# A two-block decoder kernel: one ScalarE copy moved behind a cast, one pair of VectorE sums moved two chunks later, and four output stores put on one queue

**Profiler page.** The page is one execution under the profiler, slowest core; times in us unless marked ns, Lnnn a source line. Parts: engine busy times, 40 slices in busy tenths (PEclk is TensorE's granted clock), DMA queues, the critical chain, the costliest instruction groups (busy, mean ns, idle before and its releaser), DMA issues.

```text
span 2077.5 us, 35496 instructions
## 1 busy us (share of the span) xinstructions
PE 2048.7 (99%) x12396; PEld 1770.0 (85%) x12396; DVE 795.4 (38%) x1792; ACT 1081.8 (52%) x1871; POOL 1579.3 (76%) x668
## 2 busy tenths in 40 slices
PE   8999999999999999999999999999999999999998
PEld 7888998888888899888888888788888888878886
DVE  2223744222322374422242237632233225663223
ACT  5445544444544553544554457654555445755553
POOL 7888756888888875688878886378887887547886
PEclk9999999999999999999999999999999999999999
DMA  7555533555555553355555554455555555444553
GB/s 246 189 186 184 183 111 124 192 186 188 178 186 191 175 183 112 129 191 187 192 174 191 182 191 135 161 169 190 188 187 180 183 185 183 138 180 157 187 191 112
DMA packets 100852, 362.33 MB, mean 174 GB/s; under 512 B 11808, under 2 KB 12448, under 8 KB 100640
## 3 DMA queue, kind: packets, MB, share of 16 engines
q1 hardware_dynamic: 100048, 359.45, 52.3%
q10 hardware_dynamic: 720, 1.74, 0.2%
HBM read 360.10 MB, written 1.05 MB: 174 GB/s over the span
## 4 chain that ended last, share of the span: by engine, by line
PE 95%; DVE 2%; issue 1%; ACT 1%; DMA 1%; SPq 0%; DVEq 0%; ACTq 0%; POOLq 0%
PE twin L589 31%; PE twin L593 19%; PE twin L651 9%; PE twin L653 9%; PE twin L652 9%; PE twin L591 4%; PE twin L592 4%; PE twin L706 1%; PE twin L635 1%; PE twin L636 1%; PE twin L637 1%; PE twin L763 1%; PE twin L769 1%; PE twin L780 1%; PE twin L836 0%
## 5 line engine op out<-in xcount | busy, mean ns | idle before, releaser
L559 POOL TENSOR_TENSOR wlo<-raw,whi 128x1024 fp32r<-128x1024 f32 x664 | 1579.0, 2407 | 482.7 <-ACT whi L1255 482.3
L1255 ACT CAST whi<-raw 128x1024 fp32r<-128x1024 f32 x664 | 677.7, 1051 | 74.5 <-PE twin L593 37.4
L593 PE MATMUL twin<-turned,wlo 128*128 128x256 f32 x1952 | 550.1, 282 | 0.0
L589 PE MATMUL twin<-turned,whi 128*128 128x512 f32 x1344 | 480.2, 400 | 1.2 <-DVE turned L1633 1.2
L589 PE MATMUL twin<-early,whi 128*128 128x512 f32 x1344 | 479.9, 398 | 0.5
L593 PE MATMUL twin<-early,wlo 128*128 128x256 f32 x1536 | 431.7, 281 | 0.0
L1693 DVE TENSOR_TENSOR twin<-twin,mix 128x512 f32<-128x512 f32 x168 | 117.5, 699 | 757.8 <-ACT mix L1314 757.8
L593 PEld LDWEIGHTS twin<-turned,wlo 128*128 128x128 f32 x1952 | 371.2, 190 | 3.3
L1314 ACT COPY mix<-twin 128x512 f32<-128x512 f32 x168 | 98.6, 587 | 438.6 <-PE twin L593 438.6
L589 PEld LDWEIGHTS twin<-turned,whi 128*128 128x128 f32 x1344 | 253.0, 188 | 63.7 <-issue 1.6
L589 PEld LDWEIGHTS twin<-early,whi 128*128 128x128 f32 x1344 | 252.5, 188 | 63.9 <-issue 2.0
(11 more groups left out here) (284 smaller groups left out, 2091.5 us busy)
## 6 DMA issues: line engine op xcount, KB each, us to landing
raw<-in_w_dram SPq DMA_DIRECT2D x680, 512.0 KB, 3.3
con<-in_con_dram ACTq DMA_DIRECT2D x1, 1113.5 KB, 7.6
x<-in_x_dram SPq DMA_DIRECT2D x2, 512.0 KB, 7.4
mix<-in_last_gain_dram SPq DMA_DIRECT2D x1, 512.0 KB, 4.4
out_dram<-xs SPq DMA_DIRECT2D x2, 256.0 KB, 2.9
out_dram<-xs ACTq DMA_DIRECT2D x2, 256.0 KB, 3.3
par<-in_par_dram SPq DMA_DIRECT2D x2, 208.0 KB, 4.5
par<-in_par_dram SPq DMA_DIRECT2D x2, 154.0 KB, 3.3
```

The lines of the kernel that those rows point to most:

```text
L559: nc.gpsimd.tensor_tensor(wlo[:, place, :], raw[:, place, :], whi[:, place, :].bitcast(F32), ALU.subtract).then_inc(split_done, 1)
L589: pe.matmul(out, hi, both.rearrange("p c n -> p (c n)"), start=start and k == 0, stop=False, skip_group_check=True)
L593: mm = pe.matmul(out[:, 0:SEQ], lo, both[:, 0, :], start=False, stop=stop and k == KD - 1, skip_group_check=True)
L1255: nc.scalar.copy(whi[:, place, :], raw[:, place, :]).then_inc(hi_done, 1)
```

**Old kernel.**

| what | value |
|---|---|
| measured time, median of 3 | 2079.25 us (2078.68 to 2079.26) |
| the profiled execution | 2079.25 us, span 2077.5 us |
| PE busy | 2048.7 us, 99% of the span |
| ACT, DVE, POOL busy | 52%, 38%, 76% |
| chain that ended last | PE 95%, DVE 2%, ACT 1%, DMA 1%, issue 1% |
| one ScalarE cast of a slot (`split_hi`), mean | 1051 ns |
| one GpSimd subtraction of a slot, mean | 2407 ns |
| granted TensorE clock | 0.999 |

**Computes.**

```python
def swiglu_2(x, w_gate, w_up, w_down):
    return (jax.nn.silu(x @ w_gate) * (x @ w_up)) @ w_down
...
def nsa_mixer(q, k_cmp, v_cmp, k_slc, v_slc, k_win, v_win, gates, ...):
    # compressed keys and values: 32 tokens each, every 16 tokens
    def compress(k, pos, w1, w2):
        blocks = k[:, :, cidx, :] + pos
        flat = blocks.reshape(B, G, n_cmp, CMP_LEN * Dh)
        return jax.nn.gelu(flat @ w1) @ w2
    kc = compress(k_cmp, pos_ck, w_ck1, w_ck2)
    vc = compress(v_cmp, pos_cv, w_cv1, w_cv2)
...
# a layer of the second block: hybrid_mixer = (compressed + selected + windowed attention
# of 8 heads, gated) beside causal attention of 8 more heads ("moba"), then @ w_out
```

**Change tried.** Three edits. ScalarE keeps the sums of pair 8 (chunk 20) behind that chunk's `split_hi` in place of ahead of it. VectorE makes the value sums (`block_sums(1, "posv")`) in chunk 20, behind `moba_remainders(8)`, in place of in chunk 18. At the end, all four stores of the output are issued by the SP queue, in the order left and right half of tile 1, left and right half of tile 0; the two right halves had been issued by ScalarE's queue.

```diff
             for at, T in enumerate(reversed(range(NT))):
-                sp.wait_ge(ev("left_ready"), at + 1)
-                sp.dma_start(out_d[:, T, 0:512], xs[:, T, 0:512]).then_inc(s_out, 16)
+                for half in range(2):
+                    cols = slice(half * 512, half * 512 + 512)
+                    sp.wait_ge(ev(("left_ready", "right_ready")[half]), at + 1)
+                    sp.dma_start(out_d[:, T, cols], xs[:, T, cols]).then_inc(s_out, 16)
...
-                    if c in WEIGHED and WEIGHED[c] >= 8:
+                    if c in WEIGHED and WEIGHED[c] >= 9:
                         sums_kept(WEIGHED[c])
...
                         split_hi(L, FFN_SLOTS + c + ahead)
-                    if c in WEIGHED and sums_end(WEIGHED[c]) and WEIGHED[c] < 8:
+                    if c in WEIGHED and sums_end(WEIGHED[c]) and WEIGHED[c] < 9:
                         sums_kept(WEIGHED[c])
...
-            for at, T in enumerate(reversed(range(NT))):
-                act.wait_ge(ev("right_ready"), at + 1)
-                nc.scalar.dma_start(out_d[:, T, 512:D], xs[:, T, 512:D]).then_inc(s_out, 16)
...
                     if c == 18:
                         block_sums(0, "posk")
+                    if c == 20:
                         block_sums(1, "posv")
```

**Effect.** Slower: a run takes 0.68% more time than it did.

The changed kernel takes 2093.18 us (2092.97 to 2093.87, median of 4) against 2079.26 us (2078.68 to 2079.46, median of 4) on the same chip: 13.9 us more, ratio 1.0068 with a 95% interval of 1.005 to 1.0086. The profiled execution took 2092.13 us with a span of 2090.3 us, and the mean granted clock of TensorE fell from 0.999 to 0.995. The forecast was 2087.2 us: right in direction, outside its range in size.

The account below looks back on a forecast made before the run. TensorE bounds the kernel and already waits for VectorE before pair 9. 2079.25 + 7.6 (3.8 us a layer of VectorE lateness) + 0.3 (stores) = 2087.2 us, range 2083.2 to 2092.0.

Parts of the forecast that it names:

- Where the change acts: Weighing of pair 9, second block's two layers: work ahead of VectorE's copy delays TensorE one for one, nothing given back.
- VectorE's own lateness: Ahead of VectorE's copy for pair 9: 0.95 us for ScalarE's cast plus 1.0 us for two sums, 1.95 us a layer.
- The collision: Value sums in chunk 20: with two SBUF operands they stand still while GpSimd subtracts, 1.85 us more a layer.
- the turn: Value sums run between GpSimd's two subtractions, waiting until about 1837.1: 3.8 us of total lateness a layer, 7.6 in all.
- The stores: Program end: four stores in a row on one queue put the last one about 0.3 us later.
- the case without a turn: Value sums cannot run between GpSimd's two subtractions: 6.1 us a layer, 12.3 us in all; no separate chance given.

**Why the prediction was right in direction, and too low by 6 us.**

**The main cause.** The change makes VectorE late at the one place where TensorE already waits for it. In each of the two layers of the second block TensorE's wait to weigh pair 9 (multiply the ninth pair's attention probabilities with its values) grew from 0.68 to 6.22 us, and during so long a wait its granted clock fell to 0.50, where it stayed for some microseconds of work. The kernel went from 2079.26 to 2093.18 us. Of these 13.9 us, by differences of medians, 7.7 are a collision between VectorE and GpSimd, 4.0 are work and waiting put ahead of the critical copy, and 2.2 are TensorE's clock.

**Where the change acts: right.** The prediction said that what is put ahead of VectorE's copy of the turned probabilities (the operand that TensorE weighs pair 9 with) delays TensorE one for one, with nothing given back later. VectorE came 5.5 us later and TensorE's wait grew by 5.54 us. With the copy's move alone the wait grew by 0.94 us and the time by 1.8; with the sums' move alone by 0.97 us and 2.6. Whether a few tenths come back is not shown: a later wait of TensorE for VectorE was 1.8 us in total before, 1.4 us after, and between 1.1 and 2.1 us in the other runs.

**VectorE's own lateness: right.** Forecast: 0.95 us for ScalarE's cast, which now stands ahead of the copy that VectorE needs, and 1.0 us for the two sums, 3.9 us in two layers. With GpSimd kept out of the way and TensorE kept busy, the changed kernel took 2082.63 us against 2078.62: 4.0 us, with an interval of 1.9 to 5.8.

**The collision: the mechanism right, the turn wrong.** The prediction read from a four-element operation with two SBUF inputs, which took 0.56 us and ended with GpSimd's subtraction, that such an operation stands still while GpSimd subtracts, and that the sums would start too late to go first. The same operation ran 16 times in that trace, in 0.17 us where GpSimd stood still and in 0.29 to 0.71 us where it ended with a subtraction. In the changed kernel that held: two sums took 4.67 us in place of 1.05, and when GpSimd was made to wait for them they took 1.05 us again and the kernel took 2084.5 us. What failed is the step in which both sums slip in between the two subtractions, 3.8 us of lateness a layer. Only the first did; the second stood through the second subtraction, and VectorE was 5.5 us late. The prediction had put 6.1 us a layer beside it, for sums that get no turn, and made it the less likely case. Nothing in the trace before shows an operation of VectorE that still waits where one subtraction ends and the next begins (the nearest, of 0.71 us at 1783.84, started within the second of a pair), so the choice between the two cases was a guess, and the price of a middle case, one turn each, was not worked out. In it the second sum ends about 0.35 us behind GpSimd's pair, and the pair is 0.2 us longer for the turn that it gives.

The Trainium skill, in "SBUF — State Buffer", section "Who interferes with whom", states that an operation of VectorE with two SBUF inputs contends with a GpSimd operation that reads SBUF, and that "Issue order, not op shape, decides who blocks." The traces agree on both: started 0.57 us behind GpSimd the sums took 4.67 us; started 0.65 us ahead of it they took 1.05 us, and it was GpSimd's pair that took 4.90 us in place of 4.69.

**The clock: missing from the sum.** The prediction counted TensorE's waiting and nothing behind it. The granted clock fell from 1.00 to 0.50 during the wait, and the stretch of products behind it, which takes 5.18 us at full clock, took 7.14 us in one layer and 6.26 in the other. With TensorE given 22 products that nobody reads in its wait the clock stayed at 1.00, the stretch took 5.18 us, and the kernel 2090.66 us, 2.2 us less above the kernel before than the change. The scatter of the runs fits this: with GpSimd held back and TensorE left idle in its wait, ten runs took 2082.79 to 2094.16 us, at mean granted clocks of 0.999 down to 0.994; with TensorE busy in that wait, 2081.00 to 2083.65 us. The rows to expect it from were not in the trace before, where TensorE's waits in the mixers are 1.1 us or less with the clock at 1.00; a forecast of nearly 4 us of waiting should still have carried a term for it. The Trainium skill, in "TensorE: Matmul & The Clock Gate", section "What's actually happening", gives the array two levels, 1.2 GHz when it has been idle and 2.4 GHz when busy; the 0.50 and 1.00 here are these two.

**The stores: a term too many.** Forecast: 0.3 us for four stores in a row on one queue. The last one is issued 0.5 us later, but the slowest takes 3.2 us from issue to landing in place of 3.7, and from the last root to the end it takes 5.4 us in place of 5.5. With the stores put back alone the kernel took 2092.94 us, no different from the change within what the runs resolve.

**The range.** The sum fell 6.0 us short: 3.4 us are the turn (5.5 in place of 3.8 us in each of two layers) and 2.2 the clock, less 0.3 for the stores; 0.7 us are not assigned. The two traces, 12.8 us apart, do add up: 11.0 us of wait for pair 9 and 3.0 us of the lower clock, less 0.9 for the first wait for the input and 0.4 for the later wait for VectorE, both shorter in the trace after, make 12.7. The upper end, 2092.0 us, was drawn from the case without a turn and no clock loss, and so the measured time lay above it, though the sums fared better than in that case.

**What to carry to other kernels.**

Before an operation with two SBUF inputs is moved on VectorE, look at what GpSimd does at the new place on the timeline, and which of the two starts first: here each edit alone cost 1.8 and 2.6 us and both together 14, since one of them put VectorE behind GpSimd's start. Price a wait of the engine that bounds the kernel by its length and by what comes after it: here a TensorE that stood for 6.2 us ran its next products at half the clock. Where a wait has several ways to be served, price each, the middle ones too, and let the range hold the sum of the worst with the terms that it would set off.

**What the runs showed of the hardware that was not expected.**

Between two subtractions of GpSimd that follow each other without a gap, a waiting operation of VectorE got one turn and no more: with both sums queued, the second subtraction took 2.55 us in place of 2.38, and the second sum took 2.58 us, ending 0.34 us behind it. The pair of sums took the same 4.67 us in both layers.

The granted clock fell to 0.50 around the end of a wait of 2.59 us, and in one layer of one trace behind a wait of 1.65 us, in a further one of 0.47 us, while in the other layer of the same trace, with the same two waits, it stayed at 1.00; behind 1.62 us, with the late copy alone, it stayed at 1.00 in both. What decides between such cases is left open.

Four stores of 256 KB each from one queue took less time each from issue to landing (2.8 us in the median) than four stores from two queues with two each (3.1 us), but they were issued further apart, and the last one was down no sooner: 5.4 us from the last root to the end with either.
